# A mixture-of-experts block on one core: three instead of two leading weight units of the next expert are split inside an expert

**Trace summary.** How to read it: one execution, slowest core, us unless ns; L and a number is a source line. 1 busy time by engine, 2 the same in 40 slices (tenths; PEclk the granted TensorE clock), 3 DMA queues, 4 the chain that set the end, 5 groups by cost and what they waited for, 6 DMA issues and landing times.

```text
span 2251.4 us, 24364 instructions
## 1 busy us (share of the span) xinstructions
PE 2121.0 (94%) x9880; PEld 1750.8 (78%) x9880; DVE 1625.2 (72%) x1554; ACT 1188.0 (53%) x1002; POOL 75.3 (3%) x78
## 2 busy tenths in 40 slices
PE   7988999998999897999887999999999999999996
PEld 6777888767788676888676888888888888888885
DVE  5775554676655476555475898889888888988897
ACT  4434543433543253443342776767676767767674
POOL 0300000030100101000100000000000000000000
PEclk9989999999999998999997999999999999999998
DMA  6313555430555343555334989989898989999894
GB/s 228 131 38 122 180 187 187 150 107 25 194 187 187 131 168 128 187 187 187 131 112 150 360 331 374 371 321 372 336 371 340 363 332 375 337 368 371 336 368 176
DMA packets 75077, 534.81 MB, mean 238 GB/s; under 512 B 8512, under 2 KB 8672, under 8 KB 10832
## 3 DMA queue, kind: packets, MB, share of 16 engines
q1 hardware_dynamic: 72688, 525.43, 62.7%
q0 software_dynamic: 2272, 7.76, 1.0%
HBM read 532.11 MB, written 1.05 MB: 237 GB/s over the span
## 4 chain that ended last, share of the span: by engine, by line
PE 84%; DVE 12%; ACT 2%; issue 1%; DMA 0%; DVEq 0%; SPq 0%; ACTq 0%
PE bank L2086 13%; PE bank L2088 13%; PE bank L2087 13%; PE bank L1681 12%; PE bank L1682 12%; PE bank L1683 12%; DVE w_lo L919 4%; PE bank L1700 2%; PE bank L1723 2%; PE bank L1709 1%; ACT w_hi L636 1%; DVE conv L1345 1%; PE bank L1932 1%; PE bank L1908 1%; PE bank L1910 1%
## 5 line engine op out<-in xcount | busy, mean ns | idle before, releaser
L919 DVE TENSOR_TENSOR w_lo<-raw,w_hi 128x2048 fp32r<-128x2048 f32 x499 | 1124.7, 2296 | 220.2 <-ACT w_hi L636 220.1
L636 ACT ACTIVATE w_hi<-raw 128x2048 fp32r<-128x2048 f32 x499 | 925.6, 1910 | 107.0 <-PE bank L1683 95.5
L1681 PE MATMUL bank<-w_hi,x_hi 128*128 128x512 f32 x944 | 381.6, 404 | 29.0 <-DVE x_lo L957 15.4
L1682 PE MATMUL bank<-w_hi,x_lo 128*128 128x512 f32 x944 | 375.0, 397 | 0.0
L1683 PE MATMUL bank<-w_lo,x_hi 128*128 128x512 f32 x944 | 375.0, 397 | 0.0
L2086 PE MATMUL bank<-w_hi,xe_hi 128*128 128x512 f32 x896 | 354.6, 396 | 6.9 <-DVE w_lo L919 6.9
L2088 PE MATMUL bank<-w_lo,xe_hi 128*128 128x512 f32 x896 | 349.6, 390 | 0.0
L2087 PE MATMUL bank<-w_hi,xe_lo 128*128 128x512 f32 x896 | 348.9, 389 | 0.0
L1681 PEld LDWEIGHTS bank<-w_hi,x_hi 128*128 128x128 f32 x944 | 182.5, 193 | 70.4 <-issue 33.0
L1683 PEld LDWEIGHTS bank<-w_lo,x_hi 128*128 128x128 f32 x944 | 181.6, 192 | 39.5
L1682 PEld LDWEIGHTS bank<-w_hi,x_lo 128*128 128x128 f32 x944 | 182.2, 193 | 36.2
(11 more groups left out here) (305 smaller groups left out, 1832.8 us busy)
## 6 DMA issues: line engine op xcount, KB each, us to landing
raw<-in_weights SPq DMA_DIRECT2D x499, 1024.0 KB, 6.2
const<-in_const POOLq DMA_DIRECT2D x1, 1028.0 KB, 6.0
x<-in_x SPq DMA_DIRECT2D x2, 512.0 KB, 5.6
gb<-in_ln_mix_g POOLq DMA_DIRECT2D x2, 512.0 KB, 3.8
gb<-in_ln_mix_b POOLq DMA_DIRECT2D x2, 512.0 KB, 5.2
gb<-in_ln_ffn_g POOLq DMA_DIRECT2D x2, 512.0 KB, 3.7
gb<-in_ln_ffn_b POOLq DMA_DIRECT2D x2, 512.0 KB, 4.8
out_x<-x SPq DMA_DIRECT2D x1, 1024.0 KB, 3.9
```

The source lines that it names most:

```text
L636: act.activation(w_hi[splits.slot(body, step, k)][:, :], raw[slot][:, :], ACT.Copy).then_inc(*me.up(s.hi_made))
L919: dve.tensor_tensor(w_lo[slot][:, :], raw[slot][:, :], w_hi[high][:, :].bitcast(F32), ALU.subtract)\
L1681: pe.matmul(out, hi[:, kt, rows], w_hi[high][:, cols], start=kt == 0, stop=False)
L1682: pe.matmul(out, lo[:, kt, rows], w_hi[high][:, cols], start=False, stop=False)
```

**Old kernel.**

| | us |
|---|---|
| median of 3 runs (2250.3 to 2252.67) | 2252.2 |
| profiled execution | 2253.08 |
| its span in the profile | 2251.4 |
| PE (TensorE matmuls) busy | 2121.0 (94%) |
| DVE (VectorE) busy | 1625.2 (72%) |
| ACT (ScalarE) busy | 1188.0 (53%) |
| w_lo (DVE), 499 units, mean of one | 1124.7, 2.296 |
| w_hi (ACT), 499 units, mean of one | 925.6, 1.910 |

**Task.**

```python
def moe_swiglu(x, w_router, e_gate, e_up, e_down):
    t = x.reshape(B * S, D)                       # 256 x 1024
    logits = (t @ w_router).astype(jnp.float32)
    top_val, top_idx = lax.top_k(logits, TOP_K)   # 2 of 8
    top_w = jax.nn.softmax(top_val, axis=-1)
    gates = jnp.sum(jax.nn.one_hot(top_idx, N_EXPERTS) * top_w[..., None], axis=1)
    for e in range(N_EXPERTS):                    # e_gate, e_up: 1024 x 3584, e_down: 3584 x 1024
        out = out + gates[:, e:e + 1] * swiglu(t, e_gate[e], e_up[e], e_down[e])

def swiglu(x, w_gate, w_up, w_down):
    return (jax.nn.silu(x @ w_gate) * (x @ w_up)) @ w_down
```

**Modification.** LEAD becomes 3: inside an expert three units of the next are split. The last expert still splits two, as do all of the second pass (LAST_LEAD). On ScalarE two leading units are now split ahead of `xe_hi[0]` (none before) and the third ahead of `y_hi[1]`. On VectorE two come ahead of `xe_lo[0]` (none before), and the third ahead of `y_lo[1]`; before, one came ahead of `y_lo[1]` and one after `xe_lo[1]`, right before the last additions (`add(1)`). The routing stage ahead of the first expert also splits three instead of two, the third behind its gathers' low parts. No load is moved.

```diff
--- before.py
+++ after.py
@@ -58,7 +58,17 @@
 
 REPEATS = (DEPTH, 1, NE, NE, 1)
 EXPERT_UNITS = 14 + 14 + 14
-LEAD = 2
+LEAD, LAST_LEAD = 3, 2
+
+
+def lead_in(body, step):
+    return LAST_LEAD if body == 3 else LEAD
+
+
+def lead_out(body, step):
+    return LAST_LEAD if body == 3 or body == 2 and step == NE - 1 else LEAD if body == 2 else 0
+
+
 LAYER1_UNITS = 14 + 4 + 16 + 16
 UNITS = (LAYER1_UNITS, 10 + 4 + 22 + 11 + 10 + 4, EXPERT_UNITS, EXPERT_UNITS, 0)
 CHUNKS = (7 + 2 + 8 + 2, 5 + 2 + 11 + 2 + 5 + 2, 7 + 1, 7 + 1, 0)
@@ -230,7 +240,7 @@
     "gb_landed": (0, 144, 0, 0, 0),
     "ws_causal": (0, 2, 0, 0, 0),
     "zeros2": (0, 2, 0, 0, 0),
-    "hi_made": (50, 63, 42, 42, 0),
+    "hi_made": (50, 64, 42, 42, 0),
     "t_hi": (28, 37, 9, 9, 0),
     "gw_high": (1, 2, 0, 0, 0),
     "act_step": (4, 10, 0, 0, 1),
@@ -506,13 +516,13 @@
                         sp.wait_ge(*me.body_end(s.logits_full, 1))
                     load(first + UNITS[1], expert, k)
 
-            for k in range(LEAD):
+            for k in range(LAST_LEAD):
                 load(first + UNITS[1], NE, k)
             sp.wait_ge(s.busiest_known.sem, 1)
             with sp.If(sp.value_load(busiest[0:1, 0:1], min_val=0, max_val=S) > P):
                 with sp.Fori(0, NE) as expert:
                     me.enter(3, expert)
-                    for k in range(LEAD, UNITS[3] + LEAD):
+                    for k in range(LAST_LEAD, UNITS[3] + LAST_LEAD):
                         load(first + UNITS[1], expert, k)
 
             sp.wait_ge(s.x_final.sem, 1)
@@ -637,7 +647,7 @@
 
             def high(until):
 
-                while me.unit < min(until, UNITS[me.body] + (LEAD if me.body >= 2 else 0)):
+                while me.unit < min(until, UNITS[me.body] + lead_out(me.body, me.step)):
                     high_part(me.body, me.step, me.unit)
                     me.unit += 1
 
@@ -868,7 +878,7 @@
 
             def expert(body, step):
                 me.enter(body, step)
-                me.unit, me.group = LEAD, 1
+                me.unit, me.group = lead_in(body, step), 1
                 for c in range(FFE // NW):
                     high(4 * c + 4)
                     b, _ = chunk(KT)
@@ -885,7 +895,7 @@
                 high(28 + 9)
                 b, b1 = chunk(FFE // P)
                 act.activation(y_hi[:, 0, :], b[:, :], ACT.Copy).then_inc(*me.up(s.y_high))
-                high(28 + 14)
+                high(EXPERT_UNITS + 2)
 
                 high_four(xe_hi[:, 0, :])
                 high(EXPERT_UNITS + LEAD)
@@ -922,7 +932,7 @@
             def low(until):
 
                 lead = LEAD if me.body >= 2 else 0
-                while me.unit < min(until, UNITS[me.body] + lead):
+                while me.unit < min(until, UNITS[me.body] + lead_out(me.body, me.step)):
 
                     dve.wait_ge(*me.at(s.hi_made, me.unit + 1 - lead))
                     low_part(me.body, me.step, me.unit)
@@ -1261,6 +1271,7 @@
                 for i in range(KT // 4):
                     low_lead(i)
                     low_four(xe_hi[:, i, :], xe_lo[:, i, :])
+                low_lead(2)
 
 
             dve.sem_inc(lo_made, spare)
@@ -1597,7 +1608,7 @@
 
             def expert(body, first, step):
                 me.enter(body, step)
-                me.unit = LEAD
+                me.unit = lead_in(body, step)
 
                 b = tbank()
                 dve.tensor_copy(sel_t[:, :, :].rearrange("p a b -> p (a b)"), b[:, 0:TT * P]).then_inc(t_read, 1)
@@ -1632,12 +1643,11 @@
                 low_y(0)
                 low(28 + 12)
                 add(0)
-                low(28 + 14)
+                low(EXPERT_UNITS + 2)
                 low_four(xe_hi[:, 0, :], xe_lo[:, 0, :])
-                low(EXPERT_UNITS + 1)
+                low(EXPERT_UNITS + LEAD)
                 low_y(1)
                 low_four(xe_hi[:, 1, :], xe_lo[:, 1, :])
-                low(EXPERT_UNITS + 2)
                 add(1)
                 dve.wait_ge(*me.at(s.acc_added, 2 * TT))
 
```

**Forecast.** TensorE was taken to bound the kernel in the eight experts. 7 x (5.0 - 1.0) = 28 us more, less 2.2 at the end, some 26 on 2252.2, gave 2278 us, 8 times in 10 within 2270 to 2285.

**After the run.** The edit cost 0.67% of the run time.

| | before | after |
|---|---|---|
| median, us | 2252.43 (4 runs, 2250.3 to 2253.26) | 2267.01 (4 runs, 2262.47 to 2267.91) |
| profiled execution, us | 2253.08 | 2262.47 |
| its span, us | 2251.4 | 2260.7 |
| ratio after to before | | 1.0067 (1.0052 to 1.0082) |

The kernel is slower by 14.6 us, 0.67%. Busy times hardly move (PE 2121.0 to 2121.6, DVE 1625.2 to 1626.8, ACT 1188.0 to 1187.8 us): work was moved, not added. The profiled execution of after is the fastest of its four and shows only 9.3 us more span, because its part ahead of the experts, whose code the change leaves as it is up to the last step of the routing, happened to be shorter: the first transposes of the first expert began at 1231.1 us against 1235.9. From there to the end it took 1029.6 us against 1015.5, so the experts, where the change acts, cost 14.1 us more.

The account below looks back on a forecast made before the run.

Parts of the forecast that it names:

- The waits for the third unit's low part go: At the seven passages between experts: TensorE's matmuls no longer wait for the next expert's third low part, minus 6.9 us.
- 2.2 us at the end: In the last expert: a 2.28 us subtraction moves from right before the last additions into idle time, ending 2.2 us sooner.
- The scatter is held up: At each passage: the late third unit's split delays the down projection output's low part, so TensorE's scatter starts 5.0 us later.
- The way to the other side: At the passages: third unit lands before the down projection ends, only gains stay, 2243 us; faster by over 0.2% given 0.03.
- The step into the first expert: From the routing stage into the first expert: may move by a microsecond either way.

**Why the prediction was right in direction and too high.**

The prediction was 2278 us (2270 to 2285); the kernel took 2267.0, against 2252.4 before.

**The main cause.** In the change, ScalarE and VectorE split the third unit of the next expert ahead of the high and low part of the down projection's second half, which TensorE's scatter needs. The unit's load is issued only 5.2 us ahead of the projection's end and lands 0.5 us ahead of it at best; 1.9 us of high part, 2.3 us of low part and 0.7 us for the output follow. TensorE waited for that 19.6 us in seven passages where it had waited for nothing of the kind. With the change's order kept and only the unit's load and its high slot, where its high part goes, freed earlier, the kernel took 2236.8 us instead of 2267.0; with the third unit moved behind the output's low part, 2239.0. Either end of the cause taken away takes the whole loss away.

**The waits for the third unit's low part go: right, and undersized.** They were put at 7 x 1.0 = 6.9 us. With only the order of the first two units changed no matmul waited at a passage, and an expert took 123.31 us against 124.69 before, so they were worth 7 x 1.38 = 9.7 us. Of the 0.4 us a passage that the printed wait lacks, 0.16 is overlap: it begins at the end of a record 0.39 us long, where the next matmul would have started after 0.23.

**2.2 us at the end: right.** From the last gather's start to the end it was 22.1 us before and 19.9 after; the last additions began 5.5 us behind that start before and 3.3 after.

**The scatter is held up: right in mechanism, and this is the step that failed, by its size.** The prediction said that the third unit "can't be split then: its load is issued at 1600.6 and lands 6.9 us later", made of it a delay of 5.0 us, and multiplied by seven. The passage it had read is the third of the seven, where TensorE indeed waited 4.38 us after the change. At the other six that load takes 4.6 to 4.9 us, in the trace of before just as in that of after, and TensorE waited 2.42 to 2.65 us. So the step that failed is the term 7 x 5.0 = 35 us, the delay of one passage taken for all. Over the 123.31 us of an expert that waits for nothing, the four passages that kept their clock lost 2.90, 2.79, 2.86 and 2.68 us, 2.8 on average; the third, with 1.8 us more of wait, 4.6. That makes 6 x 2.8 + 4.6 = 21.4 us of stalls instead of 35.

**A fall of the clock was not foreseen.** At three of the seven passages the granted clock was 0.50 for some 3 us behind the stall, and these took 1.3 to 1.6 us more than the stall accounts for (4.36 and 4.13 against 2.8, and 6.23 against 4.6), 4.5 us in all; in that time matmuls came 0.43 us apart instead of 0.23. The Trainium skill, TensorE: Matmul & The Clock Gate, section "Loop structure matters more than you think", gives as its bad case a loop in which a long wait for a DMA stands ahead of every matmul, so that TensorE runs at the lower clock. Here one wait of TensorE stands in a whole expert, at the end of a chain that begins with a load; the clock fell at three passages, and not at the four others, whose waits of 2.42 to 2.65 us were as long as those of two of the three (2.49 us).

**The sum.** Stalls +21.4, clock +4.5, old waits -9.7, the end -2.2: +14.0 us, against 14.1 from the first expert on in the two traces and 14.6 between the medians. The prediction's own terms were +35.0, 0, -6.9 and -2.2. It missed by 11 us and not by more because the clock's fall, which it did not know of, made up for a part of the stalls that it had too many; that is luck.

**The way to the other side** that the prediction named was that the unit lands before the down projection ends, so nothing is delayed. At six passages it does, by 0.3 to 0.5 us, and the delay is there all the same: what must fit ahead of the end is the landing and the 4.2 us of splitting. With the load gone 7 us earlier and the high slot still late, the low part ended 1.8 us behind the projection's end, and 0.8 us a passage were left.

**The step into the first expert** did not move: from its first transposes to its last gather it took 120.6 us before and 120.6 after.

**A check on the load's time.** The Trainium skill, DMA: Bandwidth & Descriptors, section "Anatomy of one DMA — SWDGE (gpsimd) path", fits a DMA at about 2.0 us plus its bytes at 436 GB/s, which by estimate is 4.4 us for 1,048,576 bytes; that fit is of loads issued from GpSimd. The loads here, issued from SyncE, took 4.6 to 4.9 us at six passages before and after the change, which is near it, and 6.9 and 6.7 us at the third, which is not.

**What to carry to other kernels.**

Work that is moved ahead of a step on the critical path costs nothing only if its data are there early enough for all of it to be done before that step could start; so look up when its load is issued, and which slot's release it waits for, before the queue position of anything is changed. A ring whose distance is taken as the shortest over all rounds carries the limit of its first round into every later one. And when a term is multiplied by the number of passages, read the row at two or three of them first: the one taken here was the exception of seven.

**What the runs showed of the hardware.**

- Stalls of the same length left TensorE's clock at 1.00 at four passages (2.42 to 2.65 us) and at 0.50 at two (2.49 us both); the third that fell had waited 4.38 us. The fourteen stalls of 0.6 to 0.9 us, in the kernels with only the low part moved behind and with only the loads freed earlier, never did. At the first passage the matmuls still came 0.24 us apart right behind the stall, and slowed to 0.43 some 0.8 us later; at the fourth they came 0.43 apart from the first on.
- The third passage's load of the third unit took 6.9 us before, 6.7 after, 7.5 with the third unit moved behind, but 4.9 with only its low part moved and with only the first two units' order changed; its bytes and the loads around it are the same. Of the 49 loads of a third unit in the seven traces four took 6.7 to 7.5 us, and in all four a packet of instructions began 0.1 to 0.8 us after the load's issue. So it did in three others, which took 4.9 to 5.1 us; in the 42 where none did, the load took 4.6 to 5.0 us. So a fetch of instructions goes with the long loads and is not enough by itself; that it is the cause is not shown.
- The part ahead of the experts took 1230.8 to 1235.9 us in the seven profiled runs, whose code is the same up to the routing, so a difference of 5 us between two single executions of this kernel says nothing of the change; the periods of the experts repeat within 0.04 us in the kernel before.
